# A hybrid two-layer prefix step on one core: the second layer's MLP with seven products of block sums in place of eight

## The chip, the core and the metric

The kernel runs on one core of a Trainium2 chip. A core has TensorE (PE, matrix products into PSUM), VectorE (DVE), ScalarE (ACT), GpSimd (POOL, which works on SBUF) and a queue for transfers (SP). Each engine runs its own list of instructions in order and waits on semaphores. The metric is the device time of one launch in microseconds (us); the time of the kernel before is the median of three runs.

## The reference, cut to what matters

Two token groups, 512 latent and 128 context tokens of 1024 features, go through two layers. Each layer normalizes, projects, runs a gated delta rule, two kinds of attention and an output projection, and then an MLP of 4096 hidden features. Only the MLP of the second layer changes:

```python
    h2 = _rms_norm(x, lp['norm2_g']) * (1 + sc2) + sh2
    x = x + g2 * (jnp.square(jax.nn.relu(h2 @ lp['w_ff1'])) @ lp['w_ff2'])
```

After the second layer a last `_rms_norm` with `final_norm_g` gives the two y outputs.

## The kernel before

Features lie on the 128 partitions and the 640 tokens on the free axis, as two halves of `HT` = 320 tokens; each half has 256 latent and 64 context tokens, which `grp` tells apart. So an activation of 1024 features is `KT` = 8 tiles of 128x640. All products are made in fp32r from a high and a low part: high weights by high data, high weights by low data, low weights by high data. A tile of output is 8 feature tiles x 3 products x 2 token halves = 48 matmuls of 320 columns (`wstat`); in the first product of the MLP the second half has two more columns, which carry the shift `sh2` for the two token groups through the weights and become the bias `BI`.

Weights come in chunks of 1 MB, each for a pair of output tiles, by `refill` on SP into one of two buffers `RAW`. ACT copies a chunk into `HI` (`split_hi`, L713), DVE takes `LO` as the difference of `RAW` and `HI` (`split_lo`, L1088). The MLP goes in four quarters: eight hidden tiles of `w_ff1`, then eight output tiles of `w_ff2` over these, added to `X`. For a hidden tile DVE multiplies the PSUM result by the norm's reciprocal root `RB` (L1117, L1118), ACT applies Relu with the bias (L1034) and Square into the high part `FH` (L1038), and POOL squares as well and subtracts to the low part `FL` (L694, L697). For an output tile DVE adds PSUM times the gate to `X` (`residual`, L1576).

Ahead of the MLP stand eight tiles of the output projection. After each of them DVE updates `X`, ACT and DVE make the normalized high and low parts `HH` and `HL` (L718, L1095), and POOL sums squares into `SQA` (`square_sum`, L567 to L571). PE turns those into a norm with `norm_sums` and `norm_turn` (L1664, L1671), with a root on ACT (L730), a reciprocal on DVE (L1111) and a copy to `RB` on ACT (L732) between. The same chain with the last `X` ends the kernel: the result is multiplied by `RB` on DVE (L1633) and POOL (L705) and stored.

## Time and profile before

| | |
|---|---|
| Runs, median of 3 | 1908.15 us (1907.25 to 1912.29) |
| Profiled execution, device time | 1910.12 us |
| Its span, first to last instruction | 1908.5 us |
| Mean granted TensorE clock | 0.987 |
| PE, DVE, ACT, POOL busy | 1814.3, 1066.0, 705.0, 464.3 us |

An engine's busy time is the time covered by its instructions as the profiler recorded them; some matmul records are missing, so a count of matmuls in a stretch is a little low. In a timeline a row is one instruction or several of the same kind in a row: start, time covered, engine, line, operation, tiles written and read, shape, count, and in brackets the idle time before it with what ended it. A granted clock of 1.00 is 2.4 GHz, 0.50 is 1.2 GHz.

### The profile page before, as it was taken

What the parts mean: (1) busy time and instruction counts of PE and PEld (TensorE: products, weight loads), DVE (VectorE), ACT (ScalarE), POOL (GpSimd) and SP (SyncE); (2) the same over time, 40 slices, a digit from 0 to 9 for tenths busy, and PEclk for the clock granted to TensorE, in tenths of its full rate; (3) what the DMA queues carried; (4) which work ended last, traced back from release to release, by engine and by line L of the source; (5) the groups of instructions that cost most, each with busy time, mean ns of one, the idle gap of its engine ahead of it and who ended that gap; (6) DMA issues with size and microseconds to landing.
All of it is one profiled execution on the core that took longest, in us unless ns stands there. A gap on an engine that the chain in (4) does not pass through costs nothing. (4 is left out here: it accounts for less than half of the span.)

```text
span 1908.5 us, 32411 instructions
## 1 busy us (share of the span) xinstructions
PE 1814.3 (95%) x13863; PEld 1722.1 (90%) x13863; DVE 1066.0 (56%) x1639; ACT 705.0 (37%) x1125; POOL 464.3 (24%) x334
## 2 busy tenths in 40 slices
PE   5999999898999999999999999889899999999996
PEld 3899976688999999999999998668899999999995
DVE  3687775567635676767655567556763323323233
ACT  2465346634341231312336533764433223131231
POOL 4000010144441230503530001105444113040244
PEclk9999999999999999999999999999999999999998
DMA  8653130111233444444132223002121221212211
GB/s 350 243 188 104 61 95 9 40 35 62 89 122 138 146 139 163 144 146 153 67 138 74 54 74 102 16 5 70 62 89 67 78 78 67 89 67 68 87 45 55
DMA packets 61147, 184.97 MB, mean 97 GB/s; under 512 B 21957, under 2 KB 34029, under 8 KB 45389
## 3 DMA queue, kind: packets, MB, share of 16 engines
q1 hardware_dynamic: 59468, 181.43, 27.6%
q8 instruction: 110, 1.80, 0.4%
q10 hardware_dynamic: 1536, 1.48, 0.2%
q14 instruction: 33, 0.26, 0.0%
HBM read 174.08 MB, written 8.72 MB: 96 GB/s over the span
## 5 line engine op out<-in xcount | busy, mean ns | idle before, releaser
L1655 PE MATMUL PS<-HH,HI 128*128 128x320 f32 (+1 forms) x1792 | 418.0, 315 | 5.2 <-DVE HL L1095 5.2
L1655 PE MATMUL PS<-HL,HI 128*128 128x320 f32 (+1 forms) x1792 | 413.2, 312 | 0.0
L1655 PE MATMUL PS<-HH,LO 128*128 128x320 f32 (+1 forms) x1792 | 411.1, 311 | 0.0
L713 ACT CAST HI<-RAW 128x2048 fp32r<-128x2048 f32 x96 | 182.7, 1903 | 470.7 <-PE PS L1655 444.1
L1655 PEld LDWEIGHTS PS<-HH,HI 128*128 128x128 f32 x1792 | 301.6, 190 | 5.8 <-issue 5.7
L1655 PEld LDWEIGHTS PS<-HL,HI 128*128 128x128 f32 x1792 | 306.8, 191 | 0.0
L1655 PEld LDWEIGHTS PS<-HH,LO 128*128 128x128 f32 x1792 | 303.9, 190 | 0.0
L1655 PE MATMUL PS<-FH,HI 128*128 128x320 f32 x1280 | 292.4, 310 | 5.5 <-issue 3.5
L1655 PE MATMUL PS<-FH,LO 128*128 128x320 f32 x1280 | 291.4, 309 | 0.0
L1088 DVE TENSOR_TENSOR LO<-RAW,HI 128x2048 fp32r<-128x2048 f32 x96 | 232.7, 2424 | 99.4 <-ACT HI L713 99.3
L1655 PE MATMUL PS<-FL,HI 128*128 128x320 f32 x1152 | 262.3, 309 | 0.0
L694 POOL TENSOR_TENSOR TC<-TC 128x640 f32<-128x640 f32 x64 | 96.7, 1510 | 587.3 <-ACT FH L1038 587.3
L1655 PEld LDWEIGHTS PS<-FH,HI 128*128 128x128 f32 x1280 | 213.5, 188 | 6.4 <-DVE LO L1088 3.9
L1655 PEld LDWEIGHTS PS<-FH,LO 128*128 128x128 f32 x1280 | 213.9, 188 | 0.0
L1655 PEld LDWEIGHTS PS<-FL,HI 128*128 128x128 f32 x1152 | 192.7, 188 | 0.0
L1576 DVE SCALAR_TENSOR_TENSOR X<-PS,MOD,X 128x512 f32<-128x512 f32 (+1 forms) x160 | 80.6, 545 | 191.8 <-PE PS L1655 191.8
L1117 DVE COPY BI<-PS 128x2 f32<-128x2 f32 x112 | 17.7, 158 | 267.5 <-PE PS L1655 251.1
L1145 DVE SCALAR_TENSOR_TENSOR MPR<-WM,CB 128x1024 f32<-128x1024 f32 x96 | 137.9, 1437 | 1.7
L1034 ACT ACTIVATE TC<-TMP,BI 128x512 f32<-128x512 f32 (+1 forms) x128 | 65.0, 556 | 194.6 <-DVE TMP L1118 194.6
L697 POOL TENSOR_TENSOR FL<-TC,FH 128x640 fp32r<-128x640 f32 x64 | 108.6, 1697 | 5.0
L1118 DVE TENSOR_TENSOR TMP<-PS,RB 128x640 f32<-128x640 f32 x112 | 91.2, 814 | 0.0
L1095 DVE SCALAR_TENSOR_TENSOR HL<-X,GAIN,HH 128x512 fp32r<-128x512 f32 x64 | 61.6, 1010 | 23.8 <-ACT HH L718 23.8
(281 smaller groups left out, 2178.3 us busy)
## 6 DMA issues: line engine op xcount, KB each, us to landing
RAW<-ws SPq DMA_DIRECT2D x96, 1024.0 KB, 4.9
WM<-adt SPq DMA_DIRECT2D x48, 512.0 KB, 3.7
ADA<-ada SPq DMA_DIRECT2D x16, 1024.0 KB, 8.1
WMX<-adt SPq DMA_DIRECT2D x16, 512.0 KB, 3.8
EG<-gc SPq DMA_DIRECT2D x20, 256.0 KB, 3.9
X<-xT SPq DMA_DIRECT2D x1, 2560.0 KB, 15.6
X<-xT SPq DMA_DIRECT2D x2, 1280.0 KB, 5.8
xs<-X SPq DMA_DIRECT2D x1, 2560.0 KB, 8.0
```

Source lines behind the costliest of these rows:

```text
L694: nc.gpsimd.tensor_tensor(TC[u][:, 0:T], TC[u][:, 0:T], TC[u][:, 0:T], ALU.mult).then_inc(S["f1_sq"], 1)
L697: nc.gpsimd.tensor_tensor(FL[:, e % 8, :], TC[u][:, 0:T], FH[:, e % 8, :].bitcast(F32), ALU.subtract).then_inc(S["f1_lo"], 1)
L713: nc.scalar.copy(HI[g % 2][:, :], RAW[g % 2][:, :]).then_inc(hi_ready, 1)
L1034: last = nc.scalar.activation(grp(TC[u][:, 0:T].rearrange("p (a b) -> p a b", a=2), g), grp(TMP[u][:, :, :], g), ACT.Relu, bias=BI[:, n % ...
L1088: nc.vector.tensor_tensor(LO[g % 2][:, :], RAW[g % 2][:, :], HI[g % 2][:, :].bitcast(F32), ALU.subtract).then_inc(lo_ready, 1)
L1095: last = nc.vector.scalar_tensor_tensor(out=grp(halves(HL, k), g), in0=grp(X[:, k, :, :], g), scalar=GAIN[:, q % 2, k, g:g + 1], in1=grp(h ...
L1117: nc.vector.tensor_copy(BI[:, n % 4, :], PS[:, 2 * (n % 2) + 1, HT:W1])
L1118: nc.vector.tensor_tensor(TMP[n % 2][:, :, :], even(n % 2), RB[:, :, :], ALU.mult).then_inc(S["w_ev"], 1)
L1145: return nc.vector.scalar_tensor_tensor(out=MPR[:, :], in0=w[:, :], scalar=1.0, in1=cond[:, g, :], op0=ALU.mult, op1=ALU.mult, accum_out=M ...
L1576: last = nc.vector.scalar_tensor_tensor(out=x, in0=grp(even(n % 2), g), scalar=MOD[:, gate + k, g:g + 1], in1=x, op0=ALU.mult, op1=ALU.add)
L1655: last = pe.matmul(bank(2 * u + a)[:, 0:e], w[:, cols], m[:, a * HT:a * HT + e], start=(k == 0 and f), stop=(k == KT - 1 and e_))
```

## The change

In the second layer (`FAST = (1,)`) each pair of output tiles is taken as a 2x2 problem of blocks: two output tiles by two token halves, with the 1024 features that are summed over cut into two halves of four tiles. Seven products of sums of blocks replace the eight products of blocks (`product`): each is 4 feature tiles x 3 parts = 12 matmuls, into four PSUM banks (`BANKS`), two of which add up two products. There are 32 pairs, 16 for the hidden tiles (the first half, `p < HALF`) and 16 for the output (the second half: four quarters of four pairs).

- Weights: `RAW` holds the four blocks of a pair. POOL makes four sums or differences of 512 columns (`weight_sums`); for each of seven operands ACT makes a high part (`weight_hi`) and DVE a low part (`weight_lo`) into a ring of eight slots, six and five products ahead of PE.
- First half's data: after each output-projection tile ACT and DVE make high and low parts of seven blocks `HB` of the normalized `X`, some of them differences of token halves or of feature halves. The last block is made within the first products.
- Results: ACT copies bank 0 to `E1` (`first_copy`), DVE forms two sums of banks (`sums`: `U2`, `U4`) and the four results (`lower_right`, `upper_left`, `upper_right`, `lower_left`). PE's fourth product waits for the copy, its sixth for `U4`, its seventh for `lower_right`.
- Hidden tiles: ACT applies Relu and Square, POOL makes four sums of the squared blocks (`hidden_sums`), SP stores the seven blocks of a pair to DRAM in three transfers (`hidden_out`).
- Second half's data: for each quarter SP loads the seven blocks of four tiles into three staging buffers `FS` (`block_in`), ACT makes the high part in `FB` (`block_split`, in the place of blocks that PE has just done with), DVE five of the low parts (`stored_lo`), POOL two (`block_lo`).
- Output: DVE adds one of the four results of a pair to `X`, ACT gates the other three, POOL adds them (`residuals`) and sums squares in the last four pairs (`finished`).
- The weights of that layer are laid out by blocks on the host, and `SQA`, `YB` (now `YF`) lie elsewhere in SBUF.

The diff, cut to its core:

```diff
+FAST = (1,)
+PAIRS7 = 32
+HALF = PAIRS7 // 2
+PRODUCTS = 7
+SLOTS = 8
+BX = HT + 2
+HI_AHEAD, LO_AHEAD = 6, 5
...
+        BANKS = (0, 3, 1, 0, 2, 3, 2)
+        SUM_OF = {1: 0, 2: 1, 5: 2}
+        VECTOR_BLOCKS, POOL_BLOCKS = (0, 1, 3, 4, 6), (2, 5)
+        STORED = (0, 3, 4, 1, 5, 2, 6)
...
+                    for p in range(PAIRS7):
+                        if g0 + p + 2 < DEPTH * CHUNKS:
+                            sp.wait_ge(F["wlo"], b["wlo"] + 7 * (p + 1))
+                            sp.dma_start(RAW[(g0 + p) % 2][:, :], t["ws"][g0 + p + 2]).then_inc(raw_in[(g0 + p) % 2], 16)
+                        if 1 <= p <= HALF:
+                            hidden_out(p - 1)
+                        if p >= HALF - 2 and p % 4 == 2 and p < PAIRS7 - 2:
+                            for i in range(3):
+                                block_in((p - HALF + 2) // 4 * PRODUCTS + i)
+                        if p >= HALF - 1 and p % 4 == 3 and p < PAIRS7 - 1:
+                            for i in range(3, PRODUCTS):
+                                block_in((p - HALF + 1) // 4 * PRODUCTS + i)
...
+                    for p in range(PAIRS7):
+                        if p + 1 < PAIRS7:
+                            weight_sums(p + 1, True)
+                        if p >= HALF and p % 4 == 0:
+                            block_lo((p - HALF) // 4 * PRODUCTS + 5)
+                        if p + 1 < PAIRS7:
+                            weight_sums(p + 1, False)
+                        if p > HALF:
+                            residuals(p - 1)
+                        if 1 <= p <= HALF:
+                            hidden_sums(p - 1)
+                        if p >= HALF - 1 and p % 4 == 3 and p < PAIRS7 - 1:
+                            block_lo((p - HALF + 1) // 4 * PRODUCTS + 2)
+                        if p > PAIRS7 - 4:
+                            finished(p - 1 - (PAIRS7 - 4), p - 1)
+                    residuals(PAIRS7 - 1)
+                    finished(3, PAIRS7 - 1)
...
+                    for w in range(7 * PAIRS7):
+                        p, i = divmod(w, PRODUCTS)
+                        if i == 1:
+                            first_copy(p)
...
+                        if w + HI_AHEAD < 7 * PAIRS7:
+                            weight_hi(w + HI_AHEAD)
...
+                        if 1 <= p <= HALF and i in (2, 3):
+                            hidden(p - 1, i - 2)
+                        if p > HALF and i in (1, 2):
+                            gated(p - 1, i - 1)
+                        last = HALF - 1 + 4 * ((p - HALF + 1) // 4)
+                        if HALF - 1 <= p < PAIRS7 - 1 and 1 <= w - 7 * last <= PRODUCTS:
+                            block_split(7 * ((p - HALF + 1) // 4) + w - 7 * last - 1)
...
+                    at_step = {2: 0, 4: 1, 7: 3, 8: 4, 11: 6}
+                    for w in range(7 * PAIRS7):
+                        p, i = divmod(w, PRODUCTS)
+                        if i == 0 and p:
+                            lower_left(p - 1)
+                            if p <= HALF:
+                                scale(p - 1, 0, 1, "c12").then_inc(F["z1"], 1)
+                                scale(p - 1, 1, 0, "c21").then_inc(F["z2"], 1)
+                        if i == 3:
+                            sums(p)
+                            if p == 0:
+                                dve.wait_ge(nrt, q + 1)
+                                nc.vector.reciprocal(RT[:, 0:NB], RT[:, 0:NB]).then_inc(nrr, 1)
+                        if i == 5:
+                            lower_right(p)
...
+                            upper_left(p)
+                        if i == 6:
+                            upper_right(p)
+                            if p < HALF:
+                                scale(p, 1, 1, "c22").then_inc(F["z2"], 1)
...
+                        if w + LO_AHEAD < 7 * PAIRS7:
+                            weight_lo(w + LO_AHEAD)
+                        c = (p - HALF + 1) // 4
+                        if HALF - 1 <= p and c < 4 and w - 7 * (HALF - 1 + 4 * c) in at_step:
+                            stored_lo(7 * c + at_step[w - 7 * (HALF - 1 + 4 * c)])
+                    lower_left(PAIRS7 - 1)
...
+                        if i == 3:
+                            pe.wait_ge(F["e1"], b["e1"] + p + 1)
+                        if i == 4 and p:
+                            pe.wait_ge(F["c21"], b["c21"] + p)
+                        if i == 5:
+                            pe.wait_ge(F["u4"], b["u4"] + p + 1)
+                        if i == 6:
+                            pe.wait_ge(F["c22"], b["c22"] + p + 1)
...
+                        for k in range(H):
...
+                            cols = slice(k * P, (k + 1) * P)
+                            for v, (x, y) in enumerate(((hi, 0), (hi, 1), (lo, 0))):
+                                last = pe.matmul(out, x[:, cols], B[:, y, k, 0:n], start=(opens and k == 0 and v == 0),
+                                                 stop=(k == H - 1 and v == 2),
+                                                 skip_group_check=not opens)
+                        last.then_inc(F["pp"], 1)
+                    for w in range(7 * PAIRS7):
+                        product(w)
+                        if w == 2:
+                            norm_sums(q)
+                        if w == 3:
+                            norm_turn(q)
```

## Rows read from the trace of the kernel before

**Rows 1.** The page, part 1: busy time, share of the span, instructions.

```profile
PE 1814.3 (95%) x13863; PEld 1722.1 (90%) x13863; DVE 1066.0 (56%) x1639; ACT 705.0 (37%) x1125; POOL 464.3 (24%) x334
```

**Rows 2.** Windows, second MLP: stretch, length, busy by engine, granted clock, DMA share, GB/s.

```profile
1456.17:1656.00 199.83, 199.83 (x1360) 199.83 (x1359) 61.56 (x72) 50.58 (x56) 43.24 (x29) 1.00 0.23 79
1656.00:1886.97 230.97, 230.93 (x1570) 230.67 (x1568) 67.23 (x80) 61.53 (x70) 69.81 (x45) 1.00 0.17 60
```

**Rows 3.** Grouped lines, 1410 to 1880: matmuls and weight loads; busy, mean ns, idle.

```profile
L1655 PE MATMUL PS<-FH,HI 128*128 128x320 f32 x550 | 125.3, 309 | 0.0
...
L1655 PEld LDWEIGHTS PS<-FH,HI 128*128 128x128 f32 x550 | 91.9, 188 | 0.0
```

**Rows 4.** Timeline of DVE: evacuations that mark the ends of tiles.

```profile
1433.25 1.01 DVE L1576 SCALAR_TENSOR_TENSOR X<-PS,MOD,X 128x512 f32<-128x512 f32 x2 [2.48 <-PE PS L1655]
...
1456.17 0.16 DVE L1117 COPY BI<-PS 128x2 f32<-128x2 f32 x1 [1.15 <-PE PS L1655]
...
1463.26 0.16 DVE L1117 COPY BI<-PS 128x2 f32<-128x2 f32 x1 [6.20 <-PE PS L1655]
...
1872.89 1.01 DVE L1576 SCALAR_TENSOR_TENSOR X<-PS,MOD,X 128x512 f32<-128x512 f32 x2 [6.03 <-PE PS L1655]
...
1886.97 1.01 DVE L1576 SCALAR_TENSOR_TENSOR X<-PS,MOD,X 128x512 f32<-128x512 f32 x2 [6.03 <-PE PS L1655]
```

**Rows 5.** Grouped lines of DVE by shape (mean ns of one behind the comma).

```profile
L1118 DVE TENSOR_TENSOR TMP<-PS,RB 128x640 f32<-128x640 f32 x32 | 26.1, 815 | 0.0
...
L1487 DVE TENSOR_TENSOR OACC<-OACC,SMALL 128x512 f32<-128x512 f32 x5 | 3.2, 686 | 0.1
...
L1362 DVE TENSOR_TENSOR ATT<-PS,RNB 128x256 f32<-128x256 f32 x20 | 8.5, 424 | 6.4 <-PE PS L1926 6.1
```

**Rows 6.** ACT: grouped lines by shape, and a Relu pair from the timeline.

```profile
L713 ACT CAST HI<-RAW 128x2048 fp32r<-128x2048 f32 x35 | 66.6, 1904 | 195.0 <-PE PS L1655 195.0
L1038 ACT ACTIVATE FH<-TC 128x640 fp32r<-128x640 f32 x32 | 23.7, 740 | 1.0
...
1457.09 1.02 ACT L1034 ACTIVATE TC<-TMP,BI 128x512 f32<-128x512 f32 x2 [3.78 <-DVE TMP L1118]
```

**Rows 7.** POOL: grouped lines by shape, 1270 to 1375.

```profile
L680 POOL TENSOR_TENSOR FL<-ATT,FH 128x512 fp32r<-128x512 f32 x4 | 5.1, 1268 | 0.0
```

**Rows 8.** Timelines of DVE and of POOL, 1449 to 1466: both at work.

```profile
1451.65 3.36 DVE L1088 TENSOR_TENSOR LO<-RAW,HI 128x2048 fp32r<-128x2048 f32 x1 [1.73 <-ACT HI L713]
...
1456.24 0.82 DVE L1118 TENSOR_TENSOR TMP<-PS,RB 128x640 f32<-128x640 f32 x1
...
1465.12 2.29 DVE L1088 TENSOR_TENSOR LO<-RAW,HI 128x2048 fp32r<-128x2048 f32 x1 [0.97 <-ACT HI L713]
...
1451.29 1.57 POOL L697 TENSOR_TENSOR FL<-TC,FH 128x640 fp32r<-128x640 f32 x1
1453.39 2.74 POOL L694 TENSOR_TENSOR TC<-TC 128x640 f32<-128x640 f32 x1 [0.52 <-ACT FH L1038]
1456.20 1.58 POOL L697 TENSOR_TENSOR FL<-TC,FH 128x640 fp32r<-128x640 f32 x1
1458.96 1.25 POOL L694 TENSOR_TENSOR TC<-TC 128x640 f32<-128x640 f32 x1 [1.17 <-ACT FH L1038]
```

**Rows 9.** Transfers: count, KB each, median us from issue to landing.

```profile
RAW<-ws SPq DMA_DIRECT2D x96, 1024.0 KB, 4.9
WM<-adt SPq DMA_DIRECT2D x48, 512.0 KB, 3.7
```

**Rows 10.** Timeline of POOL at the end: the last squares.

```profile
1888.12 1.25 POOL L569 TENSOR_TENSOR TC<-X 128x640 f32<-128x640 f32 x1 [4.14 <-DVE X L1576]
1889.45 1.53 POOL L571 TENSOR_TENSOR SQA<-SQA,TC 128x640 f32<-128x640 f32 x1
```

**Rows 11.** Delta rule, first layer: a wait of PE (timeline), the window behind it.

```profile
384.35 3.78 PE L2027 MATMUL PS<-SS,KE 128*128 128x128 f32 x16 [4.78 <-DMA SS<-s]
...
384.30:389.90 5.60, 5.55 (x21) 5.19 (x22) 2.42 (x3) 0.00 (x0) 2.55 (x2) 0.50 0.02 5
```

More of the change, by code:

```diff
@@ L159, in build @@
         HL = place("HL", [P, KT, WS], F32R, r_h + KT * WS * 4)
-        YB = place("YB", [P, KT, 2, HT], F32, r_h)
         r_z = region(12 * CW * 4 + H * T * 4)
@@ L181, in build @@
         LW = place("LW", [P, 2, LEAF, LEAF], F32, r_x + 12288)
-        SQA = place("SQA", [P, T], F32, r_t + 24576)
         NW = [place(f"NW{i}", [P, T], F32, r_o + i * T * 4) for i in range(4)]
@@ L200, in build @@
         GT = place("GT", [P, NB, 16])
-        KD = place("KD", [P, NM, LEAF])
+        r_kd = region(NM * LEAF * 4)
+        KD = place("KD", [P, NM, LEAF], F32, r_kd)
+        SQA = place("SQA", [P, T], F32, r_kd)
         GCT = place("GCT", [P, 2, P])
@@ L534, in _ @@
                     refill(g0 + 12)
+                    if l in FAST:
+                        for n in range(13, 16):
+                            refill(g0 + n)
+                        fast_loads(l)
+                        continue
                     for n in range(13, CHUNKS):
@@ L559, in _, with square_sum @@
             def _(pool):
-                def square_sum(n, x):
+                def square_sum(n, x, tmp=None, ks=range(KT)):
                     c = 15 * n
-                    for k in range(KT):
+                    tmp = TC[0][:, 0:T] if tmp is None else tmp
+                    for k in ks:
                         t_ = x(k)
@@ L1045, in done @@
                         else:
[L1046 removed]
+                            nc.scalar.activation(YF[:, k, :, :], X[:, k, :, :], ACT.Identity,
                                                  scale=FG[:, k:k + 1]).then_inc(y_fg, 1)
@@ L1586, in next_mod @@
                         mod_tile(n, n - MF, WM[n % 3], CB)
+                    if l in FAST:
+                        fast_mlp(l, residual)
+                        continue
                     q = 2 * l + 1
@@ L1672, in norm_turn, with fast_mlp, product @@
                     last.then_inc(nrb, 1)
+                def fast_mlp(l):
+                    o, b, q = base(l), fast_base(l), 2 * l + 1
+                    def product(w):
+                        p, i = divmod(w, PRODUCTS)
+                        first, second = p < HALF, p >= HALF
+                        n = BX if first else HT
+                        pe.wait_ge(F["wlo"], b["wlo"] + w + 1)
+                        if p == 0 and i in (0, 2):
+                            pe.wait_ge(S["w_ev"], o["w_ev"] + PT_ + KT - 1)
+                        if p == 0 and i in (1, 4):
+                            pe.wait_ge(S["w_ev"], o["w_ev"] + PT_ + KT)
+                        if p == 0 and i in (0, 4, 6):
+                            pe.wait_ge(F["sxl"], b["sxl"] + {0: 1, 4: 2, 6: 3}[i])
+                        if i == 0 and p:
+                            pe.wait_ge(F["c11"], b["c11"] + p)
+                        if i == 1 and p:
+                            pe.wait_ge(F["c12"], b["c12"] + p)
+                        if i == 2 and p:
+                            pe.wait_ge(F["u2"], b["u2"] + p)
+                        if i == 3:
[6 more added lines that the diff above has]
+                            pe.wait_ge(F["c22"], b["c22"] + p + 1)
+                        if second and p % 4 == 0:
+                            c = (p - HALF) // 4
+                            name, own = ("fbp", POOL_BLOCKS) if i in POOL_BLOCKS else ("fbv", VECTOR_BLOCKS)
+                            pe.wait_ge(F[name], b[name] + len(own) * c + own.index(i) + 1)
+                        out = bank(BANKS[i])[:, 0:n]
+                        hi, lo = WHL[:, w % SLOTS, 0, :], WHL[:, w % SLOTS, 1, :]
+                        B = HB[i] if first else FB[i]
+                        opens = i in (0, 1, 2, 4)
+                        for k in range(H):
+                            if p == 0:
+                                pe.wait_ge(F["hbl"], b["hbl"] + {0: 2 * k + 1, 1: 2 * k + 2, 2: 9 + 4 * k, 3: 10 + 4 * k, 4: 11 + 4 * k,
+                                                                 5: 12 + 4 * k, 6: 25 + k}[i])
+                            cols = slice(k * P, (k + 1) * P)
[6 more added lines that the diff above has]
+                        product(w)
+                        if w == 2:
+                            norm_sums(q)
+                        if w == 3:
+                            norm_turn(q)
```

386 lines of the change are left out of this document (377 added, 9 removed).

## The prediction

> **What bounds the kernel now.** First the page's busy times: TensorE (PE) is busy 95% of the span, no other engine over 56% [rows 1]. Then the windows of the second layer's MLP: PE is busy for the whole of both stretches at full granted clock, DVE for under a third, POOL for a fifth to a third [rows 2]. The grouped lines say the same from the other side: the matmuls have no idle time before them, and there are as many weight loads as matmuls, so each matmul already comes with its own load [rows 3]. DVE's evacuations give the pace: 7.09 us a tile in the first product, and two tiles in 14.08 us in the second [rows 4]. A tile is 48 matmuls, so one matmul takes 147.7 or 146.7 ns, and a pair of tiles 14.18 or 14.08 us. The MLP lasts from the evacuation of the last out-projection tile to that of the last tile, 1433.25 to 1886.97: 453.7 us [rows 4]. All that the change can win lies there.
>
> **What is removed.** Seven products of 12 matmuls replace 96 matmuls a pair: 84. At 147.7 ns (two more columns in each of the first half's, so I round up) a pair takes 12.4 us in the first half, at 146.7 ns 12.32 us in the second; a product takes 1.77. The 32 pairs: 16 x 12.4 + 16 x 12.32 = 395.5 us, 58.2 less than now. The eight-block work of DVE, ACT and POOL that goes was hidden beside PE and gives nothing.
>
> **What is added, for each pair.** Prices alone, by nearest forms: DVE 512 columns 0.69, 320 columns 0.49 (between 256 at 0.42 and 640 at 0.82), 1280 columns 1.48 (by 0.69 and the 2048 columns of split_lo at 2.29, below) [rows 5]. ACT 0.63 for 512, 0.47 for 320, 1.27 for 1280 (line through 640 at 0.74 and 2048 at 1.90) [rows 6]. POOL 1.27 for 512 [rows 7], 1.57 for 640 [rows 8], hence 0.82 for 320 and 3.07 for 1280.
> First half: DVE 7 weight_lo (4.83), three scalings by RB (1.47), five sums and two tiny ones from PSUM (about 2.8): 9.1. ACT 7 weight_hi, one copy of bank 0, two Relu (1.02) and Square (0.74): 8.4. POOL four weight sums and four sums of hidden blocks: 8.4. Each is under 12.4, so by busy time alone PE would stay the bound.
>
> **The port that DVE and POOL share.** The timeline shows two cases. A DVE split_lo of 2048 columns that takes 2.29 alone took 3.36 when it was issued at 1451.65, while a POOL operation ran until 1452.86; the POOL operation issued behind it at 1453.39 took 2.74 instead of 1.25 and got on only when DVE ended at 1455.01 [rows 8]. Each waited out the other but for 0.14 or 0.13 us. DVE's product of PSUM with RB beside POOL took its usual 0.82 [rows 8]: only DVE operations with both inputs in SBUF take part. In the new kernel these are weight_lo, the scalings and stored_lo, and all of POOL's. So their times add up: in the first half 6.30 for DVE and 8.36 for POOL, 14.66, less 0.26 for each of eight POOL operations: 12.6 us a pair, just over PE's 12.4.
> The order makes it worse. I laid one pair after the other with these prices. POOL cannot start its four hidden sums before ACT has squared both tiles, 7.7 us into the pair; they then meet weight_lo of steps 3 to 5, each of which waits out one. Behind these on DVE stands lower_right, which frees bank 2 for the seventh product: it comes some 1.2 us late, PE waits, and DVE ends the pair 3 us behind. The first three pairs come out at 12.4, 13.9 and 13.8 and it stays there. Excess 1.4 us for each of pairs 1 to 14: **+19.6** (bounds: 0 if DVE's lead absorbs it, 2.3 a pair if nothing overlaps).
> The Trainium skill ("SBUF — State Buffer", section "Who interferes with whom") says that whoever issues first holds the pair for the whole instruction and the other fully blocks. By that rule a pair costs 14.7, and the excess is 32 us in place of 19.6; the rows show 0.13 us less at each change of hands, and I go by the rows.
> Second half, ordinary pair: no scalings, three residual sums on POOL: 4.83 + 5.08 + 2.46 less 1.8 = 10.5 us of port. Laid by hand it stays at PE's pace: **0**.
>
> **Changes of block.** Every fourth pair from 15 on (15, 19, 23, 27) the seven stored blocks of the next quarter come from DRAM through three staging buffers. Added: seven ACT copies (8.9), five DVE stored_lo (7.4), two POOL block_lo (6.1) and four loads that wait for a free buffer. A load of 640 KB is not in the trace; 512 KB lands in 3.7 and 1024 KB in 4.9 [rows 9], so 4.0. The chain that decides: block 6 takes block 3's buffer, whose stored_lo stands on DVE behind the last product of the pair (12.4 + 0.5 + 0.7 + 1.5 = 15.1), then the load (19.1), block_split on ACT (20.4), and only behind that in ACT's queue the copy of bank 0 (20.9), without which the fourth product of the next pair, due at 17.6, may not start. So at least 3.2 us of waiting each time. ACT also stands at blocks 3, 4 and 5, block 5 waits for POOL's block_lo, and block_lo holds the port for 3 us: laid by hand, 8 us for each of three, and 11 for the first, where SP issues those loads only after the hidden sums of pair 14. **+35** (bounds 13 and 48). SP's weight refill stands behind these waits and behind the three stores of each pair; it asks for pair p+2 half a pair early, so I cost it at nothing, up to 4.9 a pair if that lead is gone.
>
> **The start.** Products 0 and 1 can follow the last out tile at once. Then DVE has to make the lower halves of four blocks, all of block 7, four weight_lo and the first sums, some 15 us of its own and of waits for POOL's square sums, before its reciprocal; PE stands at norm_turn for that with product 4 behind it. I place the reciprocal at 1451.5 and the end of pair 0 at 1458, where 1433.25 + 12.4 = 1445.6 would be PE's pace: **+12.5** (6 to 16).
>
> **The end.** Square sums of two X tiles a pair on POOL (5.6 us) make it late in the last three pairs: **+2** (0 to 6). After the last product now one square and one sum remain, 1888.12 to 1890.98 [rows 10]; then it is gated, two residual sums and four square operations: **+6** (4 to 8). Output is as before.
>
> **PE's clock.** After a wait of 4.78 us the granted clock stood at 0.50, the 1.2 GHz level, for a stretch of 5.6 us in which PE worked [rows 11]. The start and the four changes leave PE standing for as long; half a stretch lost each time would be 2.8, part of which the other queues use to catch up. I take 1.2 each: **+6** (0 to 14).
>
> **The sum.** 395.5 + 12.5 + 19.6 + 35 + 2 + 6 = 470.6 for the MLP, 16.9 over 453.7; with the end 6, 22.9. Span 1908.5 to 1931.4. The profiled execution took 1910.12, 1.6 over its span and 2.0 over the median of the three runs, so the median to expect is **1931**.
>
> **Rivals.**
> 1. Faster: the lead of DVE's queue (weight_lo five products ahead) absorbs the port's waits. It decides at lower_right: if that gets on within a product's 1.77 us less its own 0.5, PE never waits in the first half. Then the first half costs 4, the changes their floor of 13, start 9, clock 2: 423.5, with the end 5, 25 below: **1883**. For it: busy sums under 12.4 on each engine. Against it: the port's sum.
> 2. No change: POOL and DVE mesh so that the first half runs at the port's sum, 12.7 with its gaps (4), and without that lag the changes cost 30 and the clock 5; 449.2 + 6: **1910**. For it: POOL's sums of weights have half a pair to spare; against it: the hidden sums can't move ahead of ACT's squares.
> 3. Much slower: every operation on the port, DVE's or POOL's, keeps the other out to its end, with nothing overlapping, in every pair: first half 14.7 a pair (32), changes 45, start 15, clock 10, end of POOL 4: 501.5 + 7: **1963**. For it: both rows of waiting come within 0.14 us of it; against it: those 0.13 us at each change of hands. That is the rule of the Trainium skill named above.
> 4. The products aren't cheaper by an eighth, so the change doesn't do what it says: now two neighbours use the same weights, after it none do, and if 10 ns of the 188 ns load [rows 3] then show in each of 2688 matmuls, that is 27 us: **1958**. Against it: the loads are one to one already.
>
> **How the numbers follow.** Forecast 0.45 (1915 to 1950), first rival 0.20, second 0.17 (1895 to 1920), third 0.15, fourth 0.03. What a measurement of this kernel can tell from no change is about 0.3%, 1902.4 to 1913.9. Faster: 0.18 of the first and 0.05 of the second, 0.23. Same: 0.02, 0.08 and 0.03 of the forecast, 0.13. Slower 0.64. The range 1890 to 1962 leaves out most of the first rival and the end of the third; the forecast's own is 1915 to 1950.
>
> **What would show it.** In the profile after: 84 matmuls of about 147 ns a pair; pairs of 13.8 in the first half and 12.3 in the second but for every fourth, seen at lower_right's spacing; weight_lo well over 0.69 on average; waits of PE for DVE at the seventh product, and of about 5 to 7 us for ACT's copy of bank 0 at pairs 16, 20, 24 and 28; a first reciprocal near 1451. If weight_lo averages under 0.8, or first-half pairs come at 12.4, the prediction is wrong in the port; if the waits at the copy are near 3, in the changes.

## The result, and the profile after

| | before | after |
|---|---|---|
| Median of four runs each, same chip | 1907.88 us | 1931.96 us (1929.29 to 1934.02) |
| Ratio after to before | | 1.0126 (1.0113 to 1.0139) |
| Profiled execution, its span | 1910.12, 1908.5 us | 1929.29, 1927.5 us |
| Mean granted TensorE clock | 0.987 | 0.975 |

The change makes the kernel 24 us slower, with fewer products. The page of after: part 1, and the line of part 6 for the transfer that before did not have (KB each, median us from issue to landing).

```profile
PE 1772.5 (92%) x13479; PEld 1675.5 (87%) x13479; DVE 1350.9 (70%) x2052; ACT 853.9 (44%) x1480; POOL 715.5 (37%) x518
...
FS<-hb SPq DMA_DIRECT2D x28, 640.0 KB, 6.1
```

PE is busy for 42 us less than in [rows 1], but now it waits: the view of PE's waits from 1425 to 1910 (what it waited for; us in total, times, longest) has 65 us.

```profile
PE PS L2250 <- ACT E L1003: 29.9, 4, 11.8
PE PS L2250 <- DVE TMP L1562: 11.4, 20, 1.4
PE PS L2196 <- POOL SQA L681: 9.5, 1, 9.5
PE PS L2203 <- DVE RT L1616: 7.1, 1, 7.1
PE PS L2250 <- issue: 5.5, 2, 4.9
```

L1003 is the copy of bank 0 at the four changes of block, L1562 lower_right ahead of the seventh product, L1616 the first norm's reciprocal, L681 the last squares. In the stretches of [rows 2] PE stood for nothing.

**First half.** The window from the copy of bank 0 of pair 1 to that of pair 15, 14 pairs (length, then busy by engine PE, PEld, DVE, ACT, POOL; clock):

```profile
1458.98:1643.52 184.54, 178.90 (x1178) 176.03 (x1177) 180.97 (x250) 106.54 (x196) 149.15 (x111) 1.00 0.49 167
```

13.18 us a pair. DVE is occupied for 181 of 184.5 us, though the same instructions take 120.6 where POOL's sums have 8 columns (first run below): the rest is waiting inside them. The timelines of DVE, POOL and PE of after show how:

```profile
1580.10 2.38 DVE L1490 TENSOR_TENSOR WHL<-RAW,WHL 128x512 fp32r<-128x512 f32 x2
1582.40 0.48 DVE L1545 TENSOR_TENSOR U<-PS,E 128x322 f32<-128x322 f32 x1
...
1583.43 2.55 DVE L1490 TENSOR_TENSOR WHL<-WSUM,WHL 128x512 fp32r<-128x512 f32 x2
1585.91 0.48 DVE L1562 TENSOR_TENSOR TMP<-PS,U 128x320 f32<-128x320 f32 x1
```

```profile
1583.27 0.88 POOL L715 TENSOR_TENSOR TT<-SQ 128x320 f32<-128x320 f32 x1 [1.34 <-ACT SQ L1020]
1584.10 1.33 POOL L716 TENSOR_TENSOR TT<-SQ 128x320 f32<-128x320 f32 x1
1585.51 1.20 POOL L718 TENSOR_TENSOR TT<-TT,SQ 128x320 f32<-128x320 f32 x1
```

```profile
1573.54 12.81 PE L2250 MATMUL PS<-HB,WHL 128*128 128x322 f32 x84 [0.77 <-DVE TMP L1562]
1586.53 12.81 PE L2250 MATMUL PS<-HB,WHL 128*128 128x322 f32 x84 [0.19 <-DVE TMP L1562]
1600.11 2.18 PE L2250 MATMUL PS<-HB,WHL 128*128 128x322 f32 x13 [0.77 <-DVE TMP L1562]
```

Two weight_lo that need 1.29 together in the first run below take 2.55 beside POOL's hidden sums, lower_right comes behind them, and PE waits for it: 0.77 in one pair, 0.19 in the next. The ends of matmuls are modelled, so these idle times come out short: PE's starts lie 12.99 and 13.58 us apart, 0.4 and 1.0 over the 12.59 of the runs below in which it does not wait. DVE's sum from PSUM (L1545) keeps its 0.48.

**A change of block.** Timelines of DVE, SP, ACT and PE at pairs 19 and 20:

```profile
1726.86 1.48 DVE L1602 TENSOR_TENSOR FB<-FS,FB 128x1280 fp32r<-128x1280 f32 x1
1728.64 2.99 DVE L1490 TENSOR_TENSOR WHL<-RAW,WHL 128x512 fp32r<-128x512 f32 x1 [0.30 <-ACT WHL L958]
...
1720.18 8.51 SPq L518 DMA_DIRECT2D FS<-hb  x3
...
1732.23 1.26 ACT L1027 CAST FB<-FS 128x1280 fp32r<-128x1280 f32 x1 [3.63 <-DMA FS<-hb]
1733.40 0.42 ACT L1003 COPY E<-PS 128x320 f32<-128x320 f32 x1
...
1733.92 6.91 PE L2250 MATMUL PS<-FB,WHL 128*128 128x320 f32 x36 [5.95 <-ACT E L1003]
```

The line of the loads in the view of DMA issues from 1714 to 1735 (KB each, median us to landing):

```profile
FS<-hb SPq DMA_DIRECT2D x4, 640.0 KB, 3.9
```

It is the predicted chain: stored_lo of block 3 ends at 1728.3, the load of block 6 follows (SP's last issue ends at 1728.7) and lands 3.9 us after that issue began, its split begins at 1732.23, and behind that in ACT's queue the copy frees PE. The three pairs from the copy of pair 19 to that of pair 22 take 46.68 us; three further kernels are shown over the same pairs below. PE's pace is 12.31 a pair, the spacing of these copies between the changes, so the change costs 46.68 - 36.93 = 9.75; the next two cost 9.9 and 10.2, and the first, counted over pairs 15 to 18, 18.8.

**The clock.** Windows inside pair 20 and behind it (clock: third number from the end): 0.50, the 1.2 GHz level, after the wait, then full.

```profile
1733.90:1737.00 3.10, 3.08 (x12) 3.10 (x13) 2.76 (x5) 3.10 (x8) 3.10 (x3) 0.50 0.64 267
1746.00:1758.00 12.00, 12.00 (x84) 12.00 (x83) 9.48 (x16) 6.00 (x12) 8.97 (x7) 1.00 0.26 89
```

Six stretches of the MLP stand at 0.50: two in the start and one at each change. PE was busy for 25.8 us in them, 12.9 us more than the same work at full clock. The MLP before had none.

**Start and end.** DVE's timeline: residuals of the first and last out tile, reciprocal, lower_left of pair 0 and of pair 31. Below it the residual of the first out tile in the kernel before.

```profile
1382.13 1.00 DVE L2105 SCALAR_TENSOR_TENSOR X<-PS,MOD,X 128x512 f32<-128x512 f32 x2
...
1431.17 1.00 DVE L2105 SCALAR_TENSOR_TENSOR X<-PS,MOD,X 128x512 f32<-128x512 f32 x2
...
1448.55 0.19 DVE L1616 RECIPROCAL RT<-RT 128x5 f32<-128x5 f32 x1
...
1457.26 0.48 DVE L1590 TENSOR_TENSOR TMP<-PS,U 128x320 f32<-128x320 f32 x1
...
1900.07 0.49 DVE L1590 TENSOR_TENSOR TMP<-PS,U 128x320 f32<-128x320 f32 x1 [1.26 <-PE PS L2250]
```

```profile
1389.79 1.00 DVE L1576 SCALAR_TENSOR_TENSOR X<-PS,MOD,X 128x512 f32<-128x512 f32 x2
```

The MLP, from 1431.17 to 1900.07, takes 468.9 us in place of 453.7 [rows 4]: 15.2 more. Behind it 27.4 us follow in place of 21.5. Between the first and last residual of the out-projection lie 49.0 us; before, its first stood at 1389.79 and its last at 1433.25 [rows 4], 43.5. These three are 26.7 us. The spans differ by 19.0 only, because the stages ahead, which the change does not touch, ended 7.7 earlier in this execution: in the profiled executions of the runs below, which leave these stages as they are too, that first residual stands anywhere from 1384.1 to 1390.1. The medians differ by 24.1.

### The profile page after: what moved, and what is told of

Read it like the earlier page. It is cut to its first block and busy times, and to the rows that moved or that the text cites. A ratio compares the mean times of both kernels' runs of the same rounds, so it can differ in the third digit from the quotient of the medians.

```text
span 1927.5 us, 33300 instructions
## 1 busy us (share of the span) xinstructions
PE 1772.5 (92%) x13479; PEld 1675.5 (87%) x13479; DVE 1350.9 (70%) x2052; ACT 853.9 (44%) x1480; POOL 715.5 (37%) x518
## 3 DMA queue, kind: packets, MB, share of 16 engines
q10 hardware_dynamic: 1536, 1.48, 0.2%
## 5 line engine op out<-in xcount | busy, mean ns | idle before, releaser
L2187 PE MATMUL PS<-HH,HI 128*128 128x320 f32 (+1 forms) x1280 | 299.6, 315 | 4.4 <-DVE HL L1441 4.4
L2187 PE MATMUL PS<-HL,HI 128*128 128x320 f32 (+1 forms) x1280 | 295.3, 312 | 0.0
L2187 PE MATMUL PS<-HH,LO 128*128 128x320 f32 (+1 forms) x1280 | 293.4, 310 | 0.0
L2250 PE MATMUL PS<-FB,WHL 128*128 128x320 f32 x1344 | 207.8, 317 | 35.5 <-ACT E L1003 29.9
L2250 PEld LDWEIGHTS PS<-FB,WHL 128*128 128x128 f32 x1344 | 204.6, 194 | 38.5 <-issue 38.5
L2250 PE MATMUL PS<-HB,WHL 128*128 128x322 f32 x1344 | 209.1, 317 | 13.4 <-DVE TMP L1562 6.7
L2250 PEld LDWEIGHTS PS<-HB,WHL 128*128 128x128 f32 x1344 | 204.9, 192 | 17.0 <-issue 11.0
L2187 PE MATMUL PS<-FH,HI 128*128 128x320 f32 x768 | 175.7, 310 | 5.9 <-issue 3.8
L2187 PE MATMUL PS<-FH,LO 128*128 128x320 f32 x768 | 174.7, 308 | 0.0
L1490 DVE TENSOR_TENSOR WHL<-RAW,WHL 128x512 fp32r<-128x512 f32 x128 | 162.7, 1281 | 15.6 <-ACT WHL L958 15.5
```

Source lines behind the costliest of these rows:

```text
L1490: nc.vector.tensor_tensor(WHL[:, w % SLOTS, 1, :], operand(g0 + p, i), WHL[:, w % SLOTS, 0, :].bitcast(F32), ALU.subtract).then_inc(F["wlo ...
L2187: last = pe.matmul(bank(2 * u + a)[:, 0:e], w[:, cols], m[:, a * HT:a * HT + e], start=(k == 0 and f), stop=(k == KT - 1 and e_))
L2250: last = pe.matmul(out, x[:, cols], B[:, y, k, 0:n], start=(opens and k == 0 and v == 0), stop=(k == H - 1 and v == 2), skip_group_check=n ...
```

## The experiments

All ratios are to the kernel before, run on the same chip in the same job; the changed kernel stood at 1.0126. The theory: PE waits for two things, the port that DVE and POOL share (first half) and the chain of loads (changes).

**POOL's work on 8 columns.** From the second pair on the weight sums and hidden sums cover 8 columns of 512 and 320:

```diff
+                        w_ = 8 if p else H * P
...
-                            nc.gpsimd.tensor_tensor(WSUM[0][:, :], a21, a22, ALU.add).then_inc(F["wsum"], 1)
+                            nc.gpsimd.tensor_tensor(WSUM[0][:, 0:w_], a21[:, 0:w_], a22[:, 0:w_], ALU.add).then_inc(F["wsum"], 1)
```

> POOL's sums of weights and of hidden blocks are made on 8 columns in place of 512 and 320 from the second pair on (the other columns keep old values); everything else stays. If the shared port is what holds the first half back, weight_lo takes 0.69 us in pairs 1 to 14 instead of 1.3, these pairs come at 12.5 us instead of 13.3, and the whole falls by 11 us there and by some more at the changes of block, to 1910 to 1920 us. If DVE's own queue (9.1 us of work a pair with its waits on PE and ACT) is what holds it back, the pairs stay at 13.3 and the time at 1930.

1911.92 us, ratio 1.0028 (1.0017 to 1.0039). The same 14 pairs, and the grouped line of weight_lo in the first half (busy, mean ns; in after 1227):

```profile
1460.01:1636.31 176.30, 176.30 (x1178) 176.30 (x1177) 120.64 (x253) 105.83 (x196) 34.20 (x112) 1.00 0.51 182
```

```profile
L1492 DVE TENSOR_TENSOR WHL<-RAW,WHL 128x512 fp32r<-128x512 f32 x55 | 37.8, 687 | 3.0 <-ACT WHL L960 3.0
```

PE never waits in these pairs: 12.59 a pair, so that is PE's own pace with 322 columns, not the 12.4 that I had. Of 184.5 us, 8.2 were POOL's doing. The later changes keep 8.2 to 8.6 us each, with waits of 5.5 at the copy, so there the weight sums are not what decides. The first one falls from 18.8 to 12.7.

**POOL busy without reading.** It could still be lateness of POOL's results and not the port. Here POOL fills the same tiles by two memsets in place of each sum:

```diff
+                        nc.gpsimd.memset(out, 0.0).then_inc(own_sem, 1)
...
+                        return nc.gpsimd.memset(out, 0.0)
```

> The same POOL operations from the second pair on are each two memsets of the full width, so POOL is as long at work as before (1.2 us for 512 columns, 0.9 for 320) but reads nothing from SBUF (the sums are left out). If DVE waits for the port, weight_lo takes 0.69 us and pairs 1 to 14 come at 12.5 us, as with the narrow sums. If they are late because POOL's results come late (the hidden sums start only after ACT's squares), the pairs stay at 13.3 us although weight_lo is short.

1914.36 us, ratio 1.0042 (1.0023 to 1.0061). Grouped lines of DVE and of POOL in the first half:

```profile
L1500 DVE TENSOR_TENSOR WHL<-RAW,WHL 128x512 fp32r<-128x512 f32 x55 | 37.8, 687 | 3.0 <-ACT WHL L968 3.0
```

```profile
L693 POOL MEMSET WSUM<- 128x512 f32 x42 | 22.2, 528 | 13.3 <-DVE WHL L1500 12.5
```

Two memsets of 0.53 stand for each sum of 1.27, a sixth less than was meant, and weight_lo takes 0.687 as beside the narrow sums; pairs come at 12.59. So it is POOL's reading of SBUF that DVE waits for. That is what the Trainium skill says ("SBUF — State Buffer", section "Who interferes with whom"): a DVE instruction with two SBUF inputs contends with a GpSimd instruction that reads SBUF, not with one that only writes it. The run agrees.

**The copy ahead of the last split.** At a change, the last block is split one step later, behind the copy of bank 0:

```diff
-                        if HALF - 1 <= p < PAIRS7 - 1 and 1 <= w - 7 * last <= PRODUCTS:
+                        split_at = {1: 0, 2: 1, 3: 2, 4: 3, 5: 4, 6: 5, 8: 6}
+                        if HALF - 1 <= p < PAIRS7 - 1 and w - 7 * last in split_at:
```

> ACT makes the last block's high part one step later, so that the copy of bank 0 for the next pair stands ahead of it in ACT's queue. If the chain load of block 6, its split, then the copy, sets the waits at pairs 16, 20, 24 and 28 (11.8 and three times 6.0 us), each falls to 0 to 2 us, 1 to 3 us come back at the seventh product, which now waits for block 6, and with fewer stretches at half clock the time falls by 12 to 18 us, to 1914 to 1920. If the work of the changes itself (8.9 us on ACT, 13.5 on the port) sets them, the waits only move to another product and the time stays within 4 us of 1932.

1934.45 us, ratio 1.0149 (1.0131 to 1.0168): nothing won. PE's waits, from 1715 to 1760 of this kernel (pairs 19 to 22), and DVE beside POOL:

```profile
PE PS L2251 <- DVE FB L1603: 3.3, 1, 3.3
PE PS L2251 <- DVE TMP L1563: 1.8, 2, 1.4
PE PS L2251 <- ACT E L1003: 1.1, 1, 1.1
```

```profile
1732.22 3.04 DVE L1491 TENSOR_TENSOR WHL<-RAW,WHL 128x512 fp32r<-128x512 f32 x1 [0.40 <-ACT WHL L958]
1735.19 2.55 DVE L1603 TENSOR_TENSOR FB<-FS,FB 128x1280 fp32r<-128x1280 f32 x1
```

```profile
1731.75 2.96 POOL L734 TENSOR_TENSOR FB<-FS,FB 128x1280 fp32r<-128x1280 f32 x1 [1.88 <-ACT FB L1027]
1734.67 1.72 POOL L702 TENSOR_TENSOR RAW<-RAW 128x512 f32<-128x512 f32 x1
```

The wait for the copy fell from 5.95 to 1.15 and two others took its place: PE waits for stored_lo of block 4, which stands behind POOL's block_lo of 2.96 and its next sum. The predicted chain is real, but it is not alone.

**Small loads.** The loads from DRAM, from the second change's on and for four blocks of the first, bring 20 of 320 columns:

```diff
-                        sp.dma_start(FS[n % 3][:, :, :], t["hb"][c, STORED[i]]).then_inc(F[f"fs{n % 3}"], 16)
+                        q_ = HT if n < 3 else 20
+                        sp.dma_start(FS[n % 3][:, :, 0:q_], t["hb"][c, STORED[i]][:, :, 0:q_]).then_inc(F[f"fs{n % 3}"], 16)
```

> Blocks 3 to 27 are loaded back from DRAM with 20 of 320 columns (the rest of the buffer keeps the block before), so that a load lands in some 2 us instead of 4 to 6; all waits, copies and splits stay. If the loads are in the chain that sets the change of block, the wait at pairs 20, 24 and 28 falls from 6.0 by 2 to 4 us and at pair 16 from 11.8 by 4 to 6, with the clock 12 to 20 us in all. If the work on ACT and the port sets it, nothing changes.

1933.25 us, ratio 1.0142 (1.0107 to 1.0177), from two executions alone: nothing won. The four loads at pairs 19 and 20 take 2.2 us in place of 3.9, and the wait for the copy grew to 7.1. DVE and POOL there:

```profile
1734.67 4.27 DVE L1603 TENSOR_TENSOR FB<-FS,FB 128x1280 fp32r<-128x1280 f32 x1
```

```profile
1734.37 3.23 POOL L735 TENSOR_TENSOR FB<-FS,FB 128x1280 fp32r<-128x1280 f32 x1 [0.17 <-ACT FB L1028]
```

With block 5 there sooner, POOL's block_lo began at 1734.37, 0.3 us ahead of DVE's stored_lo of block 3, which then took 4.27 in place of 1.48, and block 6 cannot be loaded before it ends. There the port gave back what the loads had saved.

**Six buffers.** From the second change on six staging buffers in place of three and loads one pair earlier; at all four changes the last split stands behind the copy of bank 0, as in 'The copy ahead of the last split', and three of DVE's low parts a step earlier:

```diff
+            return n % 3 if n < PRODUCTS else n % PRODUCTS % 6
...
+                            for i in range(6 if p > HALF else 3):
...
+                        split_at = {1: 0, 2: 1, 3: 2, 4: 3, 5: 4, 6: 5, 8: 6}
...
+                    at_step = {2: 0, 4: 1, 6: 3, 7: 4, 10: 6}
```

> Three staging buffers become six from the second change of block on (pairs 19, 23, 27); the loads of blocks 0 to 5 are asked for one pair earlier, the high parts and DVE's low parts of blocks 3 to 6 stand one or two steps earlier in their queues. The first change keeps three buffers. The same numbers are computed by the same instructions. Theory (the load chain and the port hold the change together, and both need room): with the blocks there early both chains shorten, the waits for the copy of bank 0 at pairs 20, 24 and 28 fall from 6.0 us to under 2, the stretches at half clock behind them go, and 5 to 8 us are won at each of three changes: 1908 to 1917. Rival (the port alone: seven low parts of 1.5 to 3 us beside a pair's ordinary work, wherever they stand): the waits move to the seventh product and to stored_lo as when the last copy was put behind bank 0's: 1928 to 1935.

1931.62 us, ratio 1.0129 (1.0114 to 1.0144). No wait for the copy is left at the later changes, yet each costs 8.7, where 9.8 to 10.2 stood before. PE at pair 20, and POOL:

```profile
1736.09 3.44 PE L2264 MATMUL PS<-FB,WHL 128*128 128x320 f32 x12 [3.83 <-DVE FB L1616]
1739.92 2.00 PE L2264 MATMUL PS<-FB,WHL 128*128 128x320 f32 x12 [0.39 <-issue]
1743.50 4.78 PE L2264 MATMUL PS<-FB,WHL 128*128 128x320 f32 x31 [1.59 <-DVE TMP L1576]
```

```profile
1721.09 4.26 POOL L747 TENSOR_TENSOR FB<-FS,FB 128x1280 fp32r<-128x1280 f32 x1 [1.11 <-ACT FB L1040]
1725.32 1.74 POOL L709 TENSOR_TENSOR WSUM<-RAW 128x512 f32<-128x512 f32 x1
...
1728.73 4.19 POOL L747 TENSOR_TENSOR FB<-FS,FB 128x1280 fp32r<-128x1280 f32 x1
```

POOL now works from 1721 to 1740 without a gap, DVE waits out one operation after the other. The rival held: with the loads out of the way the port sets nearly the same price. As the order of the copy changed with the buffers, the 1.1 to 1.5 us of each can't be put down to one of the two.

**The start** in another order: normalized halves that need no new tile are made ahead of the wait for it, weights' low parts behind the residuals, sums and reciprocal two steps earlier:

```diff
+                        if k >= H:
+                            act.wait_ge(F["hbl"], b["hbl"] + 8 + 4 * (k - H))
+                            normed(0, k - H)
...
-                        if i == 3:
+                        if w == 1 or i == 3 and p:
                             sums(p)
```

> Only the order of work in the out-projection's last tiles and in pair 0 changes: ACT makes the first of the normalized halves ahead of its wait for the next tile, DVE's first four low parts of weights stand behind the last residuals in place of ahead of them, and the sums with the norm's reciprocal come at step 1 in place of step 3, the root on ACT at step 1. Theory (the start is a queue: DVE reaches the reciprocal late because of the blocks' lower halves, and PE stands at the norm's turn for it): the waits of PE of 7 to 8 us at the norm fall by half, the reciprocal comes 5 to 8 us sooner: 1923 to 1928. Rival (what is missing there is the work itself, DVE's and ACT's for eight tiles at more than PE's 7 us a tile, in whatever order): the wait moves to the products that need these blocks, 1930 to 1934.

1927.14 us, ratio 1.0104 (1.0087 to 1.0121), 4 us below the changed kernel's ratio. The two intervals overlap a little, but the traces agree: the out-projection's residuals span 45.6 us in place of 49.0, the wait at the norm fell from 7.1 to 0.6, that ahead of product 1 from 4.9 to 1.4, and one of 2.3 for a block's low part came in; out-projection and MLP together are 7.0 us shorter in the profiled execution.

**The end** on DVE, which gates and adds all four results of the last three pairs:

```diff
+LATE = PAIRS7 - 3
...
+                            late(p, 0, 1)
+                            late(p, 1, 1)
```

> In the last three pairs DVE gates and adds all four results of a pair to X by itself, as it does for one of them anyway, in place of ACT's gating and POOL's sums; POOL squares each of the two tiles when it is there. Theory (behind the last product stands a chain over three engines: DVE's result, ACT's gating, POOL's two sums, four square operations): from the last evacuation to the end 27.4 us become 23 to 25: 1927 to 1930. Rival (POOL's squares set the end, not the sums ahead of them, and DVE's more work delays the last pairs): 1931 to 1934.

1933.31 us, ratio 1.0137 (1.0122 to 1.0152): no gain. From the last evacuation to the end 4.3 us were won, and the last pairs, now with more on DVE, lost 3.0 of them. The three edits together:

> The three edits together (six staging buffers, the order of the start, the end on DVE). They lie in different stretches, so if each theory holds the gains add: 1932 less 15 to 24, less 4 to 9, less 2 to 4, 1895 to 1911, near or below the kernel before (1908). If the rivals hold in all three: 1926 to 1935. The change of the first half (12.5 us by the port) stays in it, so under the theory nothing below 1895 is to be expected.

1920.14 us, ratio 1.0075 (1.0062 to 1.0087). That is above the theory's range and below the rival's; the later changes cost 8.7, the first 18.7.

**Scaling out of PSUM.** If the port is the cause, an operation with one operand in PSUM should be free of it. Three results of each pair of the first half, from the second on, are written to free banks and scaled from there:

```diff
+                        return bank(5 + m + m * a)[:, 0:HT] if aside(p) else TMP[m][:, a, :]
...
-                        x = TMP[m][:, a, :]
-                        return nc.vector.tensor_tensor(x, x, RB[:, a, :], ALU.mult)
+                        return nc.vector.tensor_tensor(TMP[m][:, a, :], result(p, m, a), RB[:, a, :], ALU.mult)
```

> In the first half, from the second pair on, DVE writes three of a pair's four results into PSUM banks that are free (5, 6 and 7) and scales them by RB from there into TMP, in place of scaling TMP in place. The same number of DVE instructions of the same size; only three operations of 0.49 us a pair have an operand in PSUM in place of two in SBUF. Theory (DVE operations with an operand in PSUM don't wait for POOL, so the port's sum for a pair falls by 1.47 us, from 12.6 to 11.1, under PE's 12.6): pairs 1 to 14 come evenly at 12.6 in place of 14.0 and 12.6, and with them 8 to 10 us: 1921 to 1925. Rival (POOL's hidden sums come late in the pair and lower_right stands behind them whatever the sum is): pairs keep 14.0 and 12.6, 1929 to 1934.

1926.9 us, ratio 1.0103 (1.0083 to 1.0123). Window of the 14 pairs, and the grouped line of the scaling (1049 ns in after, from SBUF):

```profile
1464.19:1640.43 176.24, 176.24 (x1178) 176.24 (x1177) 169.03 (x251) 105.86 (x196) 146.08 (x111) 1.00 0.49 175
```

```profile
L1606 DVE TENSOR_TENSOR TMP<-PS,RB 128x320 f32<-128x320 f32 x33 | 14.8, 474 | 0.0
```

PE stands for nothing: 8.3 us won in these pairs with POOL's work unchanged. The time is 2 us over the theory's range; between the two ratios lie 4.4 us, and they are known to 2.5 and 3.8, while in the profiled executions the MLP fell from 468.9 to 461.2. The edit also lets lower_right go ahead without waiting for its old place in SBUF, but in these pairs of after DVE stood idle for nothing ahead of L1562. The same section of the Trainium skill has the rule, that a DVE instruction with at most one SBUF input, outside the modes that use both ports, does not contend with GpSimd; 474 ns beside a POOL that is busy for 146 of 176 us agrees.

**Gating out of PSUM** in the second half, by DVE, in place of ACT's gating and POOL's sums:

```diff
-                            residuals(p - 1)
...
-                            gated(p - 1, i - 1)
...
+                            last = nc.vector.scalar_tensor_tensor(out=x, in0=cond(result(p, m, a), g),
+                                                                  scalar=MOD[:, 5 * KT + k, g:g + 1], in1=x,
+                                                                  op0=ALU.mult, op1=ALU.add)
```

> In the second half DVE writes the three results into those banks, multiplies by the gate and adds to X from there (two operations of 0.33 us each, one operand in PSUM); ACT's gating and POOL's three residual sums (2.5 us a pair, all in SBUF) fall away. Staging, loads and the low parts of blocks are as in the changed kernel. Theory (a change of block is held by the load chain and by the port's sum of two pairs, 34 us against PE's 24.6): the port's sum falls by 5 in the two pairs, the chain of loads stays, so the waits for the copy of bank 0 fall from 6 to 4 or 5 and 1 to 2 us are won at each of three changes, with 2 us at the end, where POOL's sums go: 1924 to 1930. Rival (the port alone): 4 us or more at each change, 1915 to 1921. Rival (DVE's own queue, now 2 us longer a pair, becomes late): no gain, 1931 or more.

1934.77 us, ratio 1.0143 (1.0126 to 1.016). The third case: DVE's own queue. PE at the change, in this kernel:

```profile
1725.51 8.66 PE L2270 MATMUL PS<-FB,WHL 128*128 128x320 f32 x48 [3.93 <-DVE PS L1563]
1738.46 7.05 PE L2270 MATMUL PS<-FB,WHL 128*128 128x320 f32 x36 [4.29 <-issue]
```

lower_right stands on DVE behind two weight_lo (3.87 together) and stored_lo of block 1 (2.55) that wait for POOL; what ended the second wait the row does not name. This change costs 12.0, the next two 11.9 and 11.7; behind the last evacuation 23.4 us follow in place of 27.4, so the end wins 4.0 of what the changes lose.

**All of it** but the edit of the end, which the gating contains, with the low part of block 5 on DVE, POOL's low part of block 2 ahead of its hidden sums and loads of the first change ahead of SP's stores:

```diff
-        VECTOR_BLOCKS, POOL_BLOCKS = (0, 1, 3, 4, 6), (2, 5)
+        VECTOR_BLOCKS, POOL_BLOCKS = (0, 1, 3, 4, 5, 6), (2,)
...
+                        if p == HALF - 1:
+                            block_in(3)
+                            block_in(4)
```

> Both edits together with the six staging buffers and the new order of the start, and three more at the changes: the low part of block 5 on DVE (1.5 us of the port in place of 3), the first change's loads ahead of the stores of pairs 13 and 14 in SP's queue, and POOL's low part of block 2 ahead of its hidden sums. Theory (port and load chain together, each worked out as a sum): first half less 10, start less 5, the first change less 4 to 8, the other three less 5 to 8 each as the port's sum of two pairs falls from 34 to about 29, the end less 2: 1885 to 1898, under the kernel before. Rival (the port can't be relieved at a change, since DVE's own work of two pairs is then 29 us against 24.6 as well): the changes keep their 9 us, only first half, start and end win: 1912 to 1918.

1904.81 us, ratio 0.9985 (0.9975 to 0.9995). That is between the theory's range and the rival's. First half, start and end won as expected, the first change fell to 12.2; the other three still cost 10.3, 7.7 and 10.4, with a wait of 3.9 to 4.0 for lower_right in the first pair of each. So DVE's order was next: lower_right goes ahead of two weight_lo and stored_lo of block 1, and the lead is made up later (the table gives the weight_lo of each step); SP asks for block 5 sooner.

```diff
+                        lows = {3: (), 4: (), 5: (w0 + 8,), 6: (w0 + 9,), 7: (w0 + 10,), 8: (w0 + 11,), 9: (w0 + 12,),
+                                10: (w0 + 13,), 11: (w0 + 14,), 12: (w0 + 15, w0 + 16), 13: (w0 + 17,), 14: (w0 + 18, w0 + 19)}
```

> The kernel with all edits, and two more, of order alone: at the first change SP asks for block 5 ahead of the stores of pair 14 (its buffer is free 6 us before it is asked for now), and at the other three DVE makes lower_right ahead of two low parts of weights and of stored block 1's, so that its lead over PE, five products, shrinks to three and is made up in the pair after. Theory (first change: the load chain, as ACT's copy of bank 0 stands behind block 5's split; others: DVE's and the port's work of two pairs, some 30 us against 24.6, of which only the lead of DVE's queue can be drawn on): the wait of 8.2 us at pair 16 falls to 2 to 4 and 1 to 2 us are won at each of the others: 1893 to 1900. Rival (the sum of two pairs alone sets the others): their waits move and their 6.5 us stay, only the first change wins: 1898 to 1901. Rival (the first change is held by the port as well): 1903 to 1906, no change.

1892.91 us, ratio 0.9934 (0.9921 to 0.9948), 12.8 us under the median of the kernel before in the same job. The window from the copy of pair 19 to that of pair 22 of after, of six buffers, of all of it, and of this kernel:

```profile
1711.61:1758.29 46.68, 39.04 (x254) 38.34 (x253) 42.23 (x48) 25.94 (x43) 37.61 (x24) 0.93 0.36 124
```

```profile
1714.00:1759.60 45.60, 39.48 (x254) 38.36 (x253) 42.64 (x48) 25.76 (x43) 37.33 (x23) 0.96 0.28 104
```

```profile
1694.68:1741.96 47.28, 40.73 (x254) 40.03 (x253) 44.38 (x70) 21.24 (x31) 22.85 (x13) 0.93 0.31 117
```

```profile
1692.43:1735.27 42.84, 38.18 (x254) 36.96 (x253) 41.95 (x67) 21.23 (x31) 21.85 (x13) 1.00 0.35 129
```

This change costs 5.9, the next two 5.8 and 6.8. In it no wait of PE is longer than 1.2 us, and the clock stays at 1.00. DVE is occupied for 41.95 of 42.84 us, so what is left looks like DVE's own work with the port's waits in it; no run took any of that away. At the first change the wait for the copy fell from 8.2 to 1.7 by SP's order, but a wait of 3.7 for the sums came in, and that change costs 12.1 as before: there the expectation of a gain failed.

## Why the prediction was right, and where it was not

1931 was forecast, 1932 measured. That the change costs time, and by which waits, was foreseen; that the number is so near is in part luck. The MLP came out at 468.9 for 470.6 because the first half was taken 11.4 us too dear, while changes, start and clock together took 62.2 for 53.5 and PE's pace 2.9 more. The out-projection's 5.6 stood at nothing in the sum, and with the stages ahead as long as in the profile of before the span would have been 1935 for 1931.4.

- **PE's pace.** The products are cheaper by an eighth in the second half as said, so the fourth rival is out: 12.31 us a pair, 146.5 ns a matmul. In the first half, where every matmul has 322 columns, it is 12.59 or 149.9 ns, by the runs in which PE waits for nothing there; I took 12.4, which is 3.0 us too little over 16 pairs. Why two columns cost that much was not tried.
- **First half, +19.6.** The port, lower_right and the seventh product are as predicted, shown by taking away POOL's reads, then by keeping most of its time without reads, then by moving DVE's operands. The size is not: 13.18 us a pair, 8.2 us in 14 pairs over PE's true pace, 10.9 over the 12.4 of the sum. My laying gave 13.8 in every pair from the third on; in truth PE's starts at the seventh product lie 13.6 and 13.0 us apart in turn. Where the laying went wrong, and why they alternate, was not tried. The port's sum of 12.6 was itself at PE's pace, so that "just over 12.4" rested on the pace that was too short.
- **Changes, +35, with some 4.8 of the clock's 6.** 48.7 measured, clock included. The three later ones: 9.8 to 10.2 for a forecast of 8 and 1.2 of clock each, waits at the copy 5.95 to 6.1 as named, and loads of 3.9 us where I had taken 4.0 between [rows 9]. The first: 18.8 for 11 and 1.2, with a wait of 11.8 at the copy. SP's loads wait there for pair 14's hidden sums (stores at 1658.3, loads from 1658.7, and ACT's copy at 1674.6), three of the four are under way together, and the view of DMA issues has 6.6 us at the median there. The chain was incomplete in one way that its price hid: beside it the port and DVE's order each cost about as much. Runs that shortened the chain alone won nothing, or 1.1 to 1.5 us a change.
- **Start, +12.5.** From the last residual to the end of pair 0 26.1 us, 13.5 over PE's pace; the reciprocal came 17.4 us behind that residual, where I had 18.3. But 5.6 us were missing ahead of it: the blocks' halves stretch the out-projection's own tiles, with 9.2 and 9.6 us between the residuals of tiles 4, 5 and 6, where before had 6.9 and 7.0. "Products 0 and 1 can follow the last out tile at once" was the step that failed: product 1 waited 4.92.
- **End.** POOL's lateness, +2: not seen apart. After the last evacuation 5.9 more for a forecast of 6.
- **Clock, +6.** At most 12.9 by the windows at 0.50; how much of that other waits would have taken anyway, no run tells.

Rival 1 (the lead absorbs the port) and rival 2 (a mesh at the port's sum) fell by the waits at L1562. Rival 3, the lock that holds to the very end, is not what the rows show: at 1728.64 a weight_lo of 0.68 took 2.99, to 1731.63, while POOL's operation of 1728.17 ended at 1731.08; that is the 0.13 us of [rows 8] again. With nothing overlapping, a pair of the first half would need 14.7 us of port; it took 13.2.

## What to carry to other kernels

A product saved is worth only as much as the engines behind it have to spare: add up, for each stage, the operations of VectorE and GpSimd that both read SBUF, as if they were one engine, and move an operand to PSUM where a bank is free. When several chains have the same length, shortening one shows nothing, so relieve all of them before giving an edit up; and in an in-order queue the work that frees a bank goes ahead of work that has lead to spare.

## What was not expected of the hardware

- A POOL memset of 512 columns, 0.53 us, does not hold up DVE at all; a POOL sum of the same tile does, for all but some 0.13 us.
- Loads of 640 KB from DRAM took 6.1 us at the median, longer than the 1024 KB of a weight chunk (4.9). Where two or three were asked for together they took 5 to 8.3 each, and where one was, 3.8 to 4.0; the last kernel asks for six together, which land one after the other at some 1.5 us (9.4 at the median). Alone, 40 KB took 2.2.
- Faster loads made a change of block no faster, as POOL then took the port 0.3 us ahead of DVE and kept it for 3.23.
